# Query weights by 128 rows of 1024 columns, four heads at once, selection one slot later

## The diff under test

From tile 1 on a chunk is 128 rows of 1024 columns, so that a packet holds 4 KB instead of 2 KB, and eight chunks give the queries of four heads, in both PSUM banks. The 16 chunks are used in steps 27 to 31 (eight) and 38 to 43 (eight). The copies of the queries, the key scores and the selection come one slot later. Tile 0 keeps its order.

```diff
--- before.py
+++ after.py
@@ -201,17 +201,26 @@
 
     if i < w_out_chunks(t):
         return lin(t, slot_of(t, 21 + i // 2))
-    i -= w_out_chunks(t)
-    return lin(t, slot_of(t, 27 + 6 * (i // 4) + i % 4))
-
-
-def query_part(t, n):
-
-    return divmod(4 * (PH // 2) - 1 - n if t >= EARLY and (t - EARLY) % 2 == 0 else n, 4)
+    return lin(t, slot_of(t, query_steps(t)[i - w_out_chunks(t)]))
+
+
+def query_steps(t):
+
+    if t == 0:
+        return [27 + 6 * (n // 4) + n % 4 for n in range(2 * PH)]
+    return (27, 27, 28, 28, 29, 30, 30, 31, 38, 38, 39, 40, 40, 41, 42, 43)
+
+
+def query_chunk(t, n):
+
+    if t == 0:
+        return n // 4 * COLS, n % 4 * 2, 2
+    half, k = divmod(2 * KC - 1 - n if t >= EARLY and (t - EARLY) % 2 == 0 else n, KC)
+    return half * 2 * COLS, k, 1
 
 
 def query_block(t, j):
-    return query_part(t, 4 * j)[0]
+    return query_chunk(t, KC * (j // 2))[0] // COLS + j % 2 if t else j
 
 
 def ring_of(t):
@@ -561,6 +570,9 @@
 
             return slice(c * TOKS, (c + 1) * TOKS)
 
+        def later(t):
+            return 1 if t else 0
+
         def rows(ap, t):
             return ap[bass.ds(t * P, P), :]
 
@@ -646,9 +658,9 @@
                 if i < w_out_chunks(t):
                     sp.dma_start(w_slot(m), w_out[i * P:(i + 1) * P, :]).then_inc(w_loaded[W_SLOT[m]], 16)
                 else:
-                    block, kp = query_part(t, i - w_out_chunks(t))
-                    sp.dma_start(w_slot(m).rearrange("p (k n) -> p k n", k=2),
-                                 w_peer_q[2 * kp * P:2 * (kp + 1) * P, block * COLS:(block + 1) * COLS]
+                    c0, k0, ks = query_chunk(t, i - w_out_chunks(t))
+                    sp.dma_start(w_slot(m).rearrange("p (k n) -> p k n", k=ks),
+                                 w_peer_q[k0 * P:(k0 + ks) * P, c0:c0 + 2 * COLS // ks]
                                  .rearrange("(k p) n -> p k n", p=P)).then_inc(w_loaded[W_SLOT[m]], 16)
 
             def store_q(u):
@@ -981,21 +993,25 @@
                     last = nc.tensor.transpose(pT8[:, k, :], hn[:, hn_buf(t), k * P:(k + 1) * P], ident[:, :])
                 last.then_inc(hn_turned.sem, 1)
 
-            def expert_query(t, j, kp):
-
-                n = 4 * j + kp
+            def expert_query(t, n):
+
                 if n == 0:
                     pe.wait_ge(hnT_ready.sem, hnT_ready.at(t, 1))
-                if j >= 2 and kp == 0:
+                c0, k0, ks = query_chunk(t, n)
+                j = n // 4 if t == 0 else n // KC * 2
+                if t == 0 and j >= 2 and n % 4 == 0:
                     pe.wait_ge(qp_kept.sem, qp_kept.at(t, j - 1))
+                if t and n == KC:
+                    pe.wait_ge(qp_kept.sem, qp_kept.at(t, 2))
                 m = W_LOAD_OF[t, n + w_out_chunks(t)]
                 pe.wait_ge(w_loaded[W_SLOT[m]], 16 * (W_TURN[m] + 1))
-                w, part_ = w_slot(m).rearrange("p (k n) -> p k n", k=2), query_part(t, n)[1]
-                for i in range(4):
-                    for k in range(2):
-                        last = nc.tensor.matmul(pT[:, j % 2, i * P:(i + 1) * P], w[:, k, i * P:(i + 1) * P],
-                                                turned[:, 2 * part_ + k, :], start=(kp == 0 and i == 0 and k == 0),
-                                                stop=(kp == 3 and k == 1), skip_group_check=True)
+                w = w_slot(m).rearrange("p (k n) -> p k n", k=ks)
+                first, final = (n % 4 == 0, n % 4 == 3) if t == 0 else (n % KC == 0, n % KC == KC - 1)
+                for i in range(8 // ks):
+                    for k in range(ks):
+                        last = nc.tensor.matmul(pT8[:, (4 * (j % 2) + i), :], w[:, k, i * P:(i + 1) * P],
+                                                turned[:, k0 + k, :], start=(first and i % 4 == 0 and k == 0),
+                                                stop=(final and k == ks - 1), skip_group_check=True)
                 last.then_inc(w_used, 1)
 
             def key_scores(t, h):
@@ -1040,8 +1056,9 @@
                         scores(t, s, 0)
                     if 21 <= s < 25:
                         out_proj(t, 2 * (s - 21))
-                    if 27 <= s < 27 + 3 * PH and (s - 27) % 6 < 4:
-                        expert_query(t, (s - 27) // 6, (s - 27) % 6)
+                    for n, step in enumerate(query_steps(t)):
+                        if step == s:
+                            expert_query(t, n)
                 if third == 1:
                     if 2 <= s < 2 + HEADS_A:
                         times_v(t, s - 2)
@@ -1049,8 +1066,9 @@
                         times_v(t, HEADS_A + (s - 11) // 2)
                     if 21 <= s < 25:
                         out_proj(t, 2 * (s - 21) + 1)
-                    if 31 <= s < 31 + 3 * PH and (s - 31) % 3 == 0:
-                        key_scores(t, (s - 31) // 3)
+                    z = s - 31 - later(t)
+                    if 0 <= z < 3 * PH and z % 3 == 0:
+                        key_scores(t, z // 3)
                 if third == 2:
                     if s < MAPS and parts(t) > 1:
                         scores(t, s, 1)
@@ -1243,9 +1261,10 @@
                     e.wait_ge(hn_turned.sem, hn_turned.at(t, 1))
                     wait_out(e, t)
                     e.activation(turned, pT8, ACT.Copy).then_inc(hnT_ready.sem, 1)
-                if 30 <= s < 30 + 3 * PH and (s - 30) % 6 == 0:
-                    j = (s - 30) // 6
-                    e.wait_ge(w_used, w_first(t) + w_out_chunks(t) + 4 * (j + 1))
+                z = s - 30 - later(t)
+                if 0 <= z < 3 * PH and z % 6 == 0:
+                    j = z // 6
+                    e.wait_ge(w_used, w_first(t) + w_out_chunks(t) + (KC * (j // 2 + 1) if t else 4 * (j + 1)))
                     if j:
                         e.wait_ge(sc_ready.sem, sc_ready.at(t, 2 * j))
                     elif t:
@@ -1513,8 +1532,9 @@
                     residual(t)
                 if s == 26:
                     norm_h(t)
-                if 32 <= s < 32 + 3 * PH:
-                    h, k = divmod(s - 32, 3)
+                z = s - 32 - later(t)
+                if 0 <= z < 3 * PH:
+                    h, k = divmod(z, 3)
                     if k == 0:
                         select_part(t, h, 0)
                     if k == 1:
```

## The program it belongs to

```python
h = h + concat([oa, ob]) @ w_out                      # attention, output projection
tok = rms_norm(h, ffn_norm_g)                         # (1024, 1024)
q = (tok @ w_q).reshape(T, 8, 2, 128)                 # w_q: 1024 x 2048
s = einsum('thcd,hckd->thck', q, sub_keys)            # 128 keys, two halves
s1, i1 = top_k(s[:, :, 0], 16); s2, i2 = top_k(s[:, :, 1], 16)
top, pos = top_k(s1[..., :, None] + s2[..., None, :], 16)
idx = e1 * 128 + e2; gates = softmax(top)             # 128 experts a token
act = gelu(einsum('cd,chkd->chk', tok, u_table[idx])) * gates
y = h + einsum('chk,chkd->cd', act, v_table[idx])
```

## Baseline

| | before |
|---|---|
| time, median of 3 runs | 3379.3 us (3361.75 to 3394.07) |
| profiled execution | 3383.15 us, span 3381.1 us |
| PE (TensorE matmul) busy | 2502.2 us, 74% |
| DVE (VectorE) busy | 2129.7 us, 63% |
| POOL (GpSimd) busy | 2090.5 us, 62% |
| ACT (ScalarE) busy | 862.0 us, 25% |
| moved by DMA | 1207.21 MB in 382029 packets, mean 357 GB/s |
| of that by the gathers' queue | 1073.87 MB in 294912 packets |
| by the queue with the weights | 130.84 MB in 82528 packets |

### Its profile

How to read it: one execution, slowest core, us unless ns; L and a number is a source line. 1 busy time by engine, 2 the same in 40 slices (tenths; PEclk the granted TensorE clock), 3 DMA queues, 4 the chain that set the end, 5 groups by cost and what they waited for, 6 DMA issues and landing times.

```text
span 3381.1 us, 33090 instructions
## 1 busy us (share of the span) xinstructions
PE 2502.2 (74%) x10304; PEld 1255.2 (37%) x10304; DVE 2129.7 (63%) x5664; ACT 862.0 (25%) x2635; POOL 2090.5 (62%) x2164
## 2 busy tenths in 40 slices
PE   8968888769888687658766687658777578765555
PEld 6754445435455233323333233323333133331111
DVE  2585557855579555885569655784658746596442
ACT  5334633125331231113211232112311123111111
POOL 0377666775667666666666656665666645666665
PEclk9988989989999788888888888888888788986777
DMA  9499999998999999999999999999899978999998
GB/s 307 174 342 379 346 371 392 401 363 305 377 379 376 401 358 373 406 374 355 331 393 389 360 337 353 405 368 331 312 377 406 360 271 312 385 400 354 368 370 318
DMA packets 382029, 1207.21 MB, mean 357 GB/s; under 512 B 43424, under 2 KB 84384, under 8 KB 381856
## 3 DMA queue, kind: packets, MB, share of 16 engines
q0 software_dynamic: 294912, 1073.87, 83.8%
q1 hardware_dynamic: 82528, 130.84, 10.8%
q10 hardware_dynamic: 4416, 0.40, 0.1%
HBM read 1197.10 MB, written 7.86 MB: 356 GB/s over the span
## 4 chain that ended last, share of the span: by engine, by line
PE 36%; DVE 17%; issue 16%; POOL 11%; DMA 9%; another core or an unknown queue 6%; ACT 4%; SPq 0%; DVEq 0%; ACTq 0%; POOLq 0%
PE psum L1031 15%; DVE big L1551 7%; PE psum L859 6%; POOL big L777 5%; POOL big L766 5%; DMA big<-in_peer_v,big 5%; PE psum L903 4%; PE psum L937 3%; DMA big<-in_peer_u,big 3%; PE psum L962 3%; PE psum L996 2%; PE psum L919 1%; DVE big L1364 1%; DVE big L1482 1%
## 5 line engine op out<-in xcount | busy, mean ns | idle before, releaser
L1031 PE MATMUL psum<-big 128*64 128x512 f32 x4096 | 1250.3, 739 | 543.2 <-issue 532.2
L777 POOL DMA_INDIRECT big<-in_peer_v,big x1024 | 1009.3, 986 | 603.1 <-issue 268.3
L766 POOL DMA_INDIRECT big<-in_peer_u,big x1024 | 1035.0, 1011 | 536.0 <-issue 311.9
L1551 DVE CUSTOM_DVE_ANT_0 big<-big,psum 128x1024 f32<-128x1024 f32 x714 | 859.7, 1218 | 359.0 <-DMA big<-in_peer_u,big 287.0
L1031 PEld LDWEIGHTS psum<-big 128*64 128x64 f32 x4096 | 317.0, 160 | 1200.3 <-issue 1184.8
L1177 ACT ACTIVATE big<-big 128x64 f32<-128x64 f32 x1024 | 296.7, 341 | 893.8 <-PE psum L1031 413.3
L1551 DVE CUSTOM_DVE_ANT_0 big<-big 128x1024 f32<-128x1024 f32 x310 | 375.2, 1226 | 80.1 <-DMA big<-in_peer_u,big 64.8
L1364 DVE CUSTOM_DVE_ANT_0 big<-psum,big 128x512 f32<-128x512 f32 (+3 forms) x192 | 110.7, 577 | 405.8 <-PE psum L903 203.9
L996 PEld LDWEIGHTS psum<-big 128*128 128x128 f32 x2048 | 254.7, 201 | 99.1 <-issue 84.4
L996 PE MATMUL psum<-big 128*128 128x128 f32 x2048 | 274.6, 289 | 18.9 <-ACT big L1245 11.9
L903 PE MATMUL psum<-KT,big 64*128 64x512 f32 (+3 forms) x384 | 193.8, 589 | 64.2 <-issue 43.0
(11 more groups left out here) (141 smaller groups left out, 2128.1 us busy)
## 6 DMA issues: line engine op xcount, KB each, us to landing
big<-in_w_peer_q SPq DMA_DIRECT2D x104, 512.0 KB
big<-in_w_in SPq DMA_DIRECT2D x24, 1024.0 KB, 11.8
big<-in_peer_u,big POOLq DMA_INDIRECT x1024
big<-in_peer_v,big POOLq DMA_INDIRECT x1024
big<-in_w_out SPq DMA_DIRECT2D x2, 4096.0 KB, 23.2
big<-in_w_out SPq DMA_DIRECT2D x16, 512.0 KB
big<-in_w_in SPq DMA_DIRECT2D x28, 256.0 KB
V<-in_w_in SPq DMA_DIRECT2D x20, 256.0 KB
```

The source lines that it names most:

```text
L766: nc.gpsimd.indirect_dma_start(out=u_ring[:, g % RU, :], out_offset=None, in_=peer_u, in_offset=bass.IndirectOffsetOnAxis(ap=idx[:, t % 2, ...
L777: nc.gpsimd.indirect_dma_start(out=v_ring[:, g % RV, :], out_offset=None, in_=peer_v, in_offset=bass.IndirectOffsetOnAxis(ap=idx_v[:, t % ...
L1031: last = nc.tensor.matmul(pAcc[half_rows(c), n, :], sel[:, (g + c) % RD, :], v_ring[:, (g + c) % RV, n * COLS:(n + 1) * COLS], start=False ...
L1551: v.tensor_tensor_reduce(out=row_, in0=row_, in1=hn_ps if g >= MOVE_PICK else hn[:, hn_buf(t), :], scale=1.0, scalar=0.0, op0=ALU.mult, op ...
```

## On the chip

Change in run time: +0.82%.

The changed kernel takes 3400.11 us (median of 20 runs, 3384.84 to 3427.1) against 3377.46 us (20 runs of the kernel before). The medians differ by 22.65 us, 0.67%. The ratio on record is 1.0082, 95% interval 1.0065 to 1.0099: slower by 0.7 to 0.8%. This ratio, like those of the experiments, is not the quotient of the two medians. Ratios on record use fast runs alone, which sets aside two of the twelve runs of the kernel with the loads held back further down: with all twelve its median lies 0.42% above the kernel before, its ratio on record is 1.0028. The profiled execution of the changed kernel has a span of 3401.4 us.

What follows compares the result with a forecast made beforehand. Tile 6's query phase was taken as bound by DMA bytes early and VectorE late. 3379 - 4 (packets) + 10 (loads) + 8 (double slots) gave about 3393, lowered to 3388 us for rows in flight; range 3350 to 3425.

Steps and rivals of the forecast that it cites:

- Loads pulled ahead of a VectorE-bound stretch: Five late tiles: four loads pulled ahead of selection add 5 us, half given back; 2 us a tile, 10 us in all.
- TensorE's double slots beside projections: Tiles 1 and 2: two chunks plus a projection need 9 us, rows and gathers wait; 2 us for each of four bursts, 8 us.
- a double slot fits: Late tiles: two chunks and a slot's rows take TensorE 6 us together, fitting a late slot of some 6 us.
- Packets of 4 KB: 88 transfers get 4 KB packets instead of 2 KB; at most 12 us over seven tiles, 4 us counted as saved.
- 402 and 409 GB/s: Tile 6's query phase: DMA rates with query loads under way and after the last, differing by 1.7%, read as small packets' cost.
- Selection one slot later: Selection delayed by a slot only shifts the same VectorE work; no time was counted for it.
- rows in flight: Rows in flight hide some of the added time, lowering the forecast from about 3393 to 3388 us.

## Review

### Why the prediction was right, and where its sum was off

**The main cause.** The new order uses eight chunks in steps 27 to 31 and so frees the ring at once: eight of a late tile's loads (tiles 3 to 7) are issued within 21 us in the traced tile, and their bytes land ahead of the selection, where DMA is already full. The new steps with the old chunks cost as much (ratio 1.0077) as the whole change (1.0082), and 1.0063 in tiles 3 to 7 alone, so the steps are the cause. Holding back five loads in tiles 3 to 7, with matmuls and chunk shape left as changed, gave 1.0028 (interval 0.9993 to 1.0064). Means over tiles 3 to 7, worked out from the starts of VectorE's dot products in the one trace of each kernel, in us:

| kernel | steps 21 to 33 | 34 to 42 | 43 to 58 | sum |
|---|---|---|---|---|
| before (selection a step earlier) | 76.5 | 55.1 | 94.0 | 225.6 |
| selection one slot later alone | 79.0 | 55.3 | 94.3 | 228.6 |
| new steps in tiles 1 and 2 only | 78.1 | 55.2 | 92.7 | 226.0 |
| changed kernel | 82.6 | 52.9 | 95.3 | 230.8 |
| old chunks, new steps | 83.2 | 51.5 | 95.4 | 230.1 |
| new steps in tiles 3 to 7 only | 84.5 | 51.4 | 96.3 | 232.2 |
| changed, loads moved in SyncE's program to no effect | 83.5 | 51.4 | 97.7 | 232.6 |
| changed, second chunk of a slot at 1/8 of its matmuls | 81.6 | 51.4 | 94.8 | 227.8 |
| the last two edits together | 82.7 | 52.0 | 92.0 | 226.6 |
| changed, loads held back | 76.8 | 56.3 | 95.1 | 228.2 |
| loads held back, 1/8 of the second chunk's matmuls | 76.7 | 56.0 | 96.2 | 229.0 |

The first column decides between loads and matmuls. Every kernel with the burst of loads has 81.6 to 84.5 us there, also the two with fewer matmuls; the two with the loads held back have 76.7 and 76.8, with all matmuls and with fewer. The sums are less sharp, because a trace is one execution and executions of one kernel differ by 1% and more: the traced ones of the held-back kernel and of the one with fewer matmuls lay 13 and 15 us below their medians, about 2 us a tile. So the low sums of the two kernels with fewer matmuls (227.8 and 226.6) don't show that TensorE is free of blame in these tiles, nor that it is to blame: their times stayed at 1.0052 and 1.0068.

The three with the old steps in these tiles have a mean of 226.7 us, the next three 231.0: 4.3 us a tile, 21 us in five tiles, which is 0.6% and agrees with the 1.0063 measured for these tiles alone. It is made of +5.6 us before the selection, -3.3 us in its first part and +2.0 us behind. By the packets, 4.2 MB of query weights move in steps 27 to 33 of a late tile rather than 2.1; the extra 2.1 MB take 5.1 us at 408 GB/s, an estimate from the 402 to 409 GB/s of the full windows.

**Loads pulled ahead of a VectorE-bound stretch: right, and close in size.** The prediction took 5 us for them, half given back by the selection, 2 us a tile, 10 us in all. The traces bear the mechanism out: 5.6 us paid, 3.3 given back, 2.3 us a tile. Missing was a further 2.0 us a tile behind, which the loads don't explain. In the measured times holding five loads back is worth 0.54%, 18 us, against the change (1.0082 less 1.0028), but only 0.23%, 8 us and not clear of noise, against its second measurement, the kernel with the loads moved in SyncE's program to no effect (1.0051). The place and the sign are shown, the size only roughly.

**TensorE's double slots beside projections: not shown.** The prediction took 8 us for tiles 1 and 2, because there two chunks and a projection fall into one slot. The new steps there alone measured 1.0005, the delay of the selection alone 0.998: 0.25%, 8 us if it is real, with overlapping intervals. The traces point the same way: steps 21 to 58 of tiles 1 and 2 took 244.0 to 251.1 us (mean 246.7) in the five kernels with the new steps and all matmuls there, 241.2 to 242.7 (mean 242.2) in the three with the old steps, some 9 us for the two tiles. How much of it is matmuls and how much loads is open; the three with fewer matmuls have 242.8 to 247.3. In the late tiles the prediction held that a double slot fits. Taking most of the second chunk's matmuls out left the burst at 1.0052 and, with the loads also moved in SyncE's program to no effect, at 1.0068. With the loads held back it went from 1.0028 to 1.0008, with overlapping intervals. TensorE's part is some 0.2%, if it is real.

**Packets of 4 KB: no gain.** The prediction counted 4 us from them. With the old chunks and their 2 KB packets in the new steps the ratio was 1.0077, with the new ones 1.0082. The 402 and 409 GB/s that it read as the price of small packets don't show one: in tile 5 the kernel before held 404 GB/s in steps 34 to 42, with 2 KB packets of the loads under way, and 405 in steps 43 to 47, without any. The Trainium skill (DMA: Bandwidth & Descriptors, "Specifications") puts the size below which a transfer falls short of line rate at 512 B; that no gain shows between 2 and 4 KB agrees.

**Selection one slot later: right.** Alone it measured 0.998, interval 0.9953 to 1.0008.

**The sum.** The terms gave 14 us (10 for the loads, 8 for the double slots, less 4 for the packets), of which 5 were struck off as hidden by rows in flight: 3388 us, 9 above the kernel before, against 3400.11 us, some 23 above it. The direction was right and the size less than half. By the traces the late tiles cost 21 us rather than 10, tiles 1 and 2 some 9 rather than 8, the packets gave nothing, and the rows in flight hid nothing that shows: in tile 5's steps 27 to 33 VectorE waited 27.2 us for rows of `peer_u`, against 19.8 us with the selection one slot later alone and 12.0 us with the loads held back (tile 5 shows it large: the idle time before its dot products in these steps, mean of tiles 3 to 7, is 26.9, 24.9 and 21.2 us). The range, 3350 to 3425 us, also held a kernel that is no slower at all, so that the time fell inside it says little for the terms.

**What stays open.** The 2.0 us behind the first part of the selection are not explained by the loads: steps 43 to 47 took 35.0 us in the changed kernel and 34.9 us with the loads held back, against 32.3 us with the later selection alone. The loads of the kernel before don't fill these steps either (0.3 MB a tile). VectorE stands idle there 4.4 to 4.7 us a tile before instructions other than its dot products, rather than 1.1 to 1.3 with the old steps, in gaps that no other engine ended by the profile. All kernels with the new steps in these tiles have them, with the loads held back too; with an eighth of the second chunk's matmuls they are 3.4 to 3.7 us. What brings them on was not tried; at 2.0 us in five tiles they are 10 us, about what the kernel with the loads held back still loses (0.28%, 9 us).

### What to carry to other kernels

Bytes are not free to move in time: a load that is pulled from a stretch paced by another engine into one that is full of transfers costs its bytes there, and only what the other engine leaves is given back. When a change uses buffers in bursts, look at what the freed ring triggers, not only at the engine that does the burst. SyncE, which here only issues transfers, followed its semaphores and not its place in the list of slots: eight loads went out in 21.54 us wherever the program had them, and a wait on VectorE's count of rows spread them. To spread loads, make the issuing engine wait on the progress that should pace it. And before a run is read, look in its trace whether the edit moved what it was to move.

### What the runs showed that was not expected

- Moving five load instructions some slots later in SyncE's program left their issue unchanged (eight in 21.54 us against 21.02 us); a wait on the rows' count spread them (five in 28.05 us) and held the DMA rate at 409 GB/s beside the selection.
- Within a burst the gathers lose more than the average tells: in 3 us of tile 5 the weights had 269 GB/s and the gathers 61, after some 400 just before.
- In tiles 3 to 7 VectorE has a spot about once a tile where small instructions (64x8 elements, 0.16 us) stand 0.5 to 3.3 us apart with no wait on another engine. It lies in step 55 (14.1 us for the slot, mean of tiles 3 to 7) in the kernel before and mostly in step 47 (12.0 us) in the changed one, while the same work took 8.4 us in tiles 1 and 2.
